# A PSUM-to-SBUF copy between the wide sums and the convolution of an LRU head

### What does this kernel compute?

```python
def _centred_depthwise_conv(x, w, b):
    y = lax.conv_general_dilated(
        x, w[:, None, :].astype(x.dtype), window_strides=(1,),
        padding=[(CONV_LEFT, CONV_W - 1 - CONV_LEFT)],
        dimension_numbers=('NWC', 'WIO', 'NWC'), feature_group_count=x.shape[-1])
    return y + b
...
def _bidir_rglru(xa, conv_w, conv_b, lru_wa, lru_ba, lru_wx, lru_bx, lru_lambda, h0_f, h0_b):
    xconv = _centred_depthwise_conv(xa, conv_w, conv_b)
    h_f = _rglru_scan(xconv, lru_wa[0], lru_ba[0], lru_wx[0], lru_bx[0], lru_lambda[0], h0_f, False)
    h_b = _rglru_scan(xconv, lru_wa[1], lru_ba[1], lru_wx[1], lru_bx[1], lru_lambda[1], h0_b, True)
    return h_f, h_b
```

### What was edited?

ACT gets a new task `empty`, which copies both banks to one SBUF tile `xa`. PE's next head waits for that copy. `tap` is one ACT instruction that reads `xa`, and the six instructions of `conv` read `xa`. The tile `xa` lies in the first half of `la`, so the copy waits for the scan of the head before in the first direction. The estimates that `plan` uses are changed as well.

```diff
--- before.py
+++ after.py
@@ -220,8 +220,9 @@
 def wide_jobs(g):
 
     h = g - GROUPS
-    jobs = [(("act", "tap", h), 1.3, [("dve", "scan", h - 2, 1), ("pe", "four")]),
-            (("dve", "conv", h), 3.8, [("act", "tap", h)])]
+    jobs = [(("act", "empty", h), 1.1, [("dve", "scan", h - 1, 0)]),
+            (("act", "tap", h), 0.9, [("act", "empty", h), ("dve", "scan", h - 2, 1), ("pe", "four")]),
+            (("dve", "conv", h), 3.2, [("act", "tap", h)])]
     for d in range(2):
         before = (h, 0) if d else (h - 1, 1)
         jobs += [(("pe", "gates", h, d), 2.6, [("dve", "conv", h), ("act", "four_out"), ("act", "gates", *before)]),
@@ -236,7 +237,7 @@
 
     if entry[0] == "wide":
         _, g, q = entry
-        return [] if q or g == GROUPS else [("dve", "conv", g - 1 - GROUPS)]
+        return [] if q or g == GROUPS else [("act", "empty", g - 1 - GROUPS)]
     _, p, c = entry
     what, j, _ = PANELS[p]
     before = [("act", "evacuate", p - 2)] if c == 0 else []
@@ -428,6 +429,7 @@
 
         lt, ld = (place(n, lru_at, [TALL], F32, 4 * TALL * (1 + i)) for i, n in enumerate(("lt", "ld")))
         la, lb = (place(n, lru_at, [2, TALL], F32, 4 * TALL * (3 + 2 * i)) for i, n in enumerate(("la", "lb")))
+        xa = la[:, 0, :]
         square_sum = place("square_sum", lru_at, [TALL + OWN], F32, 8 * kb)
         rstd = place("rstd", lru_at, [TALL + OWN], F32, 12 * kb)
         squares = place("squares", u_at, [SQUARES, TALL], F32, 4 * kb)
@@ -526,7 +528,8 @@
         evacuated, columns_ready, columns_used = sem("evacuated"), sem("columns_ready"), sem("columns_used")
         four_ready, four_out = sem("four_ready"), sem("four_out")
         pooled_ready = sem("pooled_ready")
-        tapped, conv_done, gate_ready, gate_out = sem("tapped"), sem("conv_done"), sem("gate_ready"), sem("gate_out")
+        emptied, tapped, conv_done = sem("emptied"), sem("tapped"), sem("conv_done")
+        gate_ready, gate_out = sem("gate_ready"), sem("gate_out")
         decayed, rooted, scanned = sem("decayed"), sem("rooted"), sem("scanned")
         lru_ready = sem("lru_ready")
         gated, merge_step, scaled = sem("gated"), sem("merge_step"), sem("scaled")
@@ -665,7 +668,7 @@
                 u = WIDE_BEFORE[entry]
                 if q == 0 and g > GROUPS:
 
-                    pe.wait_ge(conv_done, g - GROUPS)
+                    pe.wait_ge(emptied, g - GROUPS)
                 pe.wait_ge(lo_done, u + 1)
                 for i in range(4):
                     k = 4 * q + i
@@ -891,17 +894,24 @@
                     act.wait_ge(columns_used, p + 1)
                     act.activation(sq2[:, PT * j:PT * j + PT, :], x2[:, PT * j:PT * j + PT, :], ACT.Square).then_inc(sq_f_done, 1)
 
+            def empty(h):
+
+                act.wait_ge(wide_used, WIDE_BEFORE["wide", GROUPS + h, 3] + 1)
+                if h:
+                    act.wait_ge(scanned, 2 * h - 1)
+                for b, a, n in ((4, 0, T), (5, T, TC)):
+                    ins = act.activation(xa[:, a:a + n], bank[:, b, 0:n], ACT.Copy)
+                ins.then_inc(emptied, 1)
+
             def tap(h):
 
-                act.wait_ge(wide_used, WIDE_BEFORE["wide", GROUPS + h, 3] + 1)
+                act.wait_ge(emptied, h + 1)
                 act.wait_ge(four_ready, 1)
                 if h >= 2:
 
                     act.wait_ge(scanned, 2 * h - 2)
-                for b, a, n in ((4, 0, T), (5, T, TC)):
-                    ins = act.activation(xcv(h)[:, a:a + n], bank[:, b, 0:n], ACT.Identity,
-                                         bias=prm_of("conv_b", h, 1), scale=prm_of("conv_w", HEADS * CONV_LEFT + h, 1))
-                ins.then_inc(tapped, 1)
+                act.activation(xcv(h)[:, :], xa, ACT.Identity, bias=prm_of("conv_b", h, 1),
+                               scale=prm_of("conv_w", HEADS * CONV_LEFT + h, 1)).then_inc(tapped, 1)
 
             def gates(h, d):
                 n = 2 * h + d
@@ -949,6 +959,8 @@
                 elif what == "four_out":
                     act.wait_ge(four_ready, 1)
                     act.activation(four_own[:, :, :].rearrange("p g n -> p (g n)"), bank[:, 3, 0:GROUPS * OWN], ACT.Copy).then_inc(four_out, 1)
+                elif what == "empty":
+                    empty(*arg)
                 elif what == "tap":
                     tap(*arg)
                 elif what == "gates":
@@ -1167,9 +1179,9 @@
                 for k in shifted:
                     weight = prm_of("conv_w", HEADS * k + h, 1)
                     shift = k - CONV_LEFT
-                    for b, a, n in ((4, 0, T), (5, T, TC)):
+                    for a, n in ((0, T), (T, TC)):
                         first, end = max(0, -shift), n - max(0, shift)
-                        src, dst = bank[:, b, first + shift:end + shift], xcv(h)[:, a + first:a + end]
+                        src, dst = xa[:, a + first + shift:a + end + shift], xcv(h)[:, a + first:a + end]
                         ins = dve.scalar_tensor_tensor(dst, src, weight, dst, ALU.mult, ALU.add)
                     if k != shifted[-1]:
                         link(ins)
```

### Where does the old version spend its time?

How to read it: one execution, slowest core, us unless ns; L and a number is a source line. 1 busy time by engine, 2 the same in 40 slices (tenths; PEclk the granted TensorE clock), 3 DMA queues, 4 the chain that set the end, 5 groups by cost and what they waited for, 6 DMA issues and landing times.

```text
span 1087.0 us, 9718 instructions; the slowest of 8 cores (1061.9 to 1087.0 us)
## 1 busy us (share of the span) xinstructions
PE 946.3 (87%) x3778; PEld 446.1 (41%) x3778; DVE 378.6 (35%) x565; ACT 296.7 (27%) x468; POOL 0.2 (0%) x4
## 2 busy tenths in 40 slices
PE   3699988999699898998999589899988888878886
PEld 0245543566466465655633233333332222212222
DVE  2542236775886697687442111200000000000001
ACT  2421124525474653752732410110000000000000
POOL 0000000000000000000000000000000000000000
PEclk7668877888788787887888678788888888888889
DMA  9999999999999999999999999999999999999996
GB/s 292 339 291 277 290 279 315 331 340 340 323 344 328 340 331 328 346 308 341 340 311 344 342 325 346 342 336 344 333 346 342 336 344 344 332 343 344 343 334 212
DMA packets 54194, 355.14 MB, mean 327 GB/s; under 512 B 6020, under 2 KB 6661, under 8 KB 12805
## 3 DMA queue, kind: packets, MB, share of 16 engines
q1 hardware_dynamic: 52710, 352.17, 97.2%
q10 hardware_dynamic: 1440, 2.36, 0.7%
HBM read 353.98 MB, written 0.52 MB: 326 GB/s over the span
## 4 chain that ended last, share of the span: by engine, by line
DMA 44%; PE 43%; DVE 7%; issue 3%; ACT 2%; SPq 1%; DVEq 0%; ACTq 0%
PE bank L643 23%; DMA late_raw<-in_stream 22%; DMA w_raw<-in_stream 19%; PE bank L699 4%; PE bank L678 3%; DMA w_raw<-in_small 3%; PE bank L679 3%; PE bank L681 3%; DVE w_raw L1076 2%; PE bank L789 2%; PE bank L720 2%; PE bank L640 1%; PE bank L777 1%; DVE xcv_even L1173 1%; PE bank L721 1%
## 5 line engine op out<-in xcount | busy, mean ns | idle before, releaser
L1076 DVE SCALAR_TENSOR_TENSOR w_raw<-w_raw,c_row 128x2048 f32<-128x2048 f32 x64 | 145.1, 2285 | 64.2 <-DMA w_raw<-in_stream 64.2
L851 ACT ACTIVATE turned<-bank 128x512 f32<-128x512 f32 x66 | 39.3, 597 | 460.2 <-PE bank L643 386.2
L643 PE MATMUL bank<-w_raw,own_u 128*64 128x512 f32 x424 | 122.6, 722 | 7.6 <-DVE own_u L1226 3.1
L643 PE MATMUL bank<-late_raw,v_f 128*64 128x512 f32 x392 | 112.6, 713 | 16.8 <-DMA late_raw<-in_stream 9.4
L678 PE MATMUL bank<-u_hi,w_hi 128*128 128x512 f32 (+1 forms) x256 | 102.0, 399 | 19.6 <-DVE w_lo L1068 9.7
L643 PE MATMUL bank<-w_raw,c_cols 128*64 128x512 f32 x256 | 81.8, 781 | 27.8 <-DMA w_raw<-in_stream 27.8
L699 PEld LDWEIGHTS bank<-const,turned 128*128 128x128 f32 x512 | 74.1, 224 | 59.3 <-issue 58.9
L643 PE MATMUL bank<-w_raw,v_f 128*64 128x512 f32 x312 | 89.5, 708 | 9.9 <-ACT turned L851 6.2
L679 PE MATMUL bank<-u_lo,w_hi 128*128 128x512 f32 (+1 forms) x256 | 92.8, 380 | 0.0
L1123 DVE TENSOR_TENSOR hid<-silu_f,bank 128x256 f32<-128x256 f32 x11 | 4.6, 421 | 246.7 <-PE bank L699 246.7
L699 PE MATMUL bank<-const,turned 128*128 128x64 f32 x512 | 82.4, 313 | 1.5 <-issue 1.5
(11 more groups left out here) (188 smaller groups left out, 850.3 us busy)
## 6 DMA issues: line engine op xcount, KB each, us to landing
w_raw<-in_stream SPq DMA_DIRECT2D x225, 1024.0 KB, 15.7
late_raw<-in_stream SPq DMA_DIRECT2D x94, 1024.0 KB, 33.2
w_raw<-in_small SPq DMA_DIRECT2D x36, 256.0 KB, 13.9
x_all<-in_x_all SPq DMA_DIRECT2D x4, 1536.0 KB, 23.6
gate_w<-in_gate_weights ACTq DMA_DIRECT2D x8, 256.0 KB, 8.4
late_raw<-in_stream SPq DMA_DIRECT2D x1, 512.0 KB, 35.7
late_raw<-in_stream SPq DMA_DIRECT2D x2, 256.0 KB, 26.8
const<-in_const SPq DMA_DIRECT2D x1, 420.0 KB, 20.0
```

The costliest lines, as they stand in the source:

```text
L643: ins = pe.matmul(bank[half, p % 2, :], rows, raw(entry, i * PW, PW), start=k < 2, stop=k >= last_k - 1)
L851: act.activation(turned[:, p % 2, :], bank[:, p % 2, :], ACT.Copy).then_inc(evacuated, 1)
L1076: dve.scalar_tensor_tensor(src, src, 1.0, c_row[:, :], ALU.mult, ALU.mult, accum_out=mod2[:, a - G1, t:t + 1]).then_inc(ada_v_done, 1)
```

### How fast was the old version?

| what | value |
|---|---|
| time, median of 3 executions (lowest to highest) | 1071.8 us (1071.15 to 1074.4) |
| span of the profiled execution, slowest core (4) | 1087.0 us |
| spans of the eight cores in it | 1061.9 to 1087.0 us |
| PE busy | 946.3 us, 87% |
| DVE busy | 378.6 us, 35% |
| ACT busy | 296.7 us, 27% |
| transfers | 355.14 MB, mean 327 GB/s |
| share of the chain that ended last | DMA 44%, PE 43%, DVE 7%, issue 3%, ACT 2% |

### Did it help?

The edit cost 8.2% of the run time.

The changed kernel took 1158.5 us (median of 6, 1156.8 to 1163.2) against 1071.4 us before (1068.7 to 1074.4). The ratio is 1.0819, with a 95% interval of 1.0787 to 1.0851. It is 87 us slower.

The account below looks back on a forecast made before the run. The prediction took the DMA transfers to set the pace from 193 to 556 us, with PE, DVE and ACT having slack. Of PE's 10 us gain little reached the end: 1071.8 - 1.5 = 1070.3 us, range 1063 to 1076 us.

Parts of the forecast that it names:

- What sets the pace: From 193 to 556 us transfers set the pace; a PE wait costs time only where the queue runs dry.
- What leaves PE's wait and what comes in its place: At each head's start, about 3.7 us of DVE's convolution leaves PE's wait; ACT's copy of 1.3 us replaces it.
- The way to the other side: Reordered plan puts `empty` behind waiting work: some 1 us later a head, 3 us lost, 1077 us; slower had chance 0.17.
- The gain: At the heads' starts PE gets back some 10 us, of which little reaches the end: 1.5 us off the total.
- ACT's extra pass: One more ACT pass over 768 columns a head, about 1 us or 8 us in all, lying off the path.

### Why was the prediction wrong?

The main cause: the change also altered what the function `plan` is told, and from that it put the tasks into another order. A head's first wide entry had been said to need the convolution of the head before, and this name pulled convolution and gates to the start of each head. The change names the copy instead, and says of the copy that it needs the first scan of the head before. The plan then leaves gates, decay, roots and scan until the copy forces them, and puts them right ahead of it, where PE stands and waits. With the name of the convolution alone put back, and all else as changed, the kernel took 1.0015 (1.0003 to 1.0027) of the time before; the changed kernel on the same chip took 1.0798 (1.0727 to 1.0869) of it.

Point by point:

- *What sets the pace.* The prediction said that the stream of weights does, and that a wait of PE costs time only where it makes the stream run dry. This held. Between 250 and 750 us the changed kernel moved 30.9 MB less, 91 us at 341 GB/s, and the kernel became 87 us slower; the two profiled executions end 73.7 us apart, as that of the kernel before had lost some 12 us of its stream ahead of this stretch.
- *What leaves PE's wait and what comes in its place.* The prediction took 3.7 us of convolution out and put 1.3 us of copy in. As sizes of instructions these are near: the convolution's six took about 3.7 us as before, and the two of the copy took 0.87 us together. As the wait they are not. The step that failed is to price the new wait by the copy's own duration, with ACT free to do it at once. PE waited 59.7 us in six waits for it, five of them of 9 to 15 us, because gates, decay, roots and scan of earlier heads stood ahead of the copy. Where head 5 begins ACT was at them for 23.5 us, 6.45 us of it waiting for PE's gates, and DVE's scan took 4.9 us more.
- *The way to the other side.* The prediction saw that the plan orders the tasks anew and that the copy may stand behind work that itself waits. It gave this 1 us a head and 1077 us in all. The term was mis-sized by about ten times: PE waited 10 us on average in each of six waits, and, at the end of the heads, 43 us where there had been 11.9 us. The sign was seen, and the size was assumed and not worked out. The sum does not come out of its own terms either: 3 us lost on 1071.8 us make 1074.8 us, and the 1077 us that were written lie above the range of 1063 to 1076 us, though slower had a chance of 0.17. The two versions of the plan could have been laid side by side: in the new one seven tasks of ACT stand at the start of head 5, with the copy last, where the old one has one.
- *The gain.* The prediction expected PE to get back 10 us and 1.5 us of it to reach the end, a ratio of 0.9986. With the name of the convolution put back in the plan, PE's waits for the copy are 15.7 us in both queues, against 23.9 us for the convolution before, and 6.5 us in PE's own queue, against 9.9 us; so about a third of that wait goes away, some 3 us and not 10. Nothing of it reaches the end: the kernel took 1.0015 (1.0003 to 1.0027) of the time before, and 1.0011 (0.9988 to 1.0033) with the whole order of before. PE then waited longer for the low halves of the weights (52.8 us in both queues against 23.2 us). That the one wait passed into the other is argued from these sums, which come from profiles with different granted clocks, and not shown by a run.
- *ACT's extra pass.* It was said to lie off the path, and in the order of before it does: the pass over 768 columns takes 1.03 us, and the kernel with it in that order took 1.0011 of the time.

How the loss divides is less clear than where it comes from. With a tile of its own for the copy, so that it no longer waits for the scan, the new order takes 1.0442 (1.0355 to 1.0530) of the time before. With the plan also told that the copy needs no scan it takes 1.0393 (1.0290 to 1.0496), and then PE hardly waits for the copy (9.8 us in both queues, against 123.1 us). So about half of the 8.2% goes with the copy's wait for the scan in that order, and half is there without it; each of the two ratios rests on two executions, on another chip than the 8.2%. In the half that stays PE still has the 43 us of waits at the end of the heads, where the kernel before has 11.9 us; that these are most of it is not shown. In the order of before the copy's wait for the scan costs nothing that can be measured: 1.0011 with it and 1.0007 without. The parts do not add up by themselves; each is a price in a given order.

In the changed kernel ACT worked in the order of its list, even where a later task was ready. The Trainium skill, page "PSUM — Partial Sum Buffer", section "Engine vs sequencer instructions", states that the queues of ScalarE (ACT) and VectorE (DVE) are strict FIFO. The trace agrees for ACT: it sat idle for 16.25 us for a 256 KiB entry while gates whose matmuls had ended 14 us before stood behind it, and began them 0.5 us after the entry had come.

### What carries over to other kernels?

Where the order of work is computed from stated needs and estimates, a change of what an entry "needs" is a change of the whole order, and it has to be read as such: print the two orders and compare them before any duration is added up. A name in such a list may do a second job (here it pulled a chain of work forward), which is lost when it is replaced by a truer and weaker one. And a short instruction that another engine waits for can cost what stands ahead of it in its own queue, and not only what it takes itself.

### What did the runs show of the hardware?

- The kernel before took 1089.1 us on one chip, 1069.8 us on another, and 1071.4 us in the first set of runs; the chips are 1.8% apart. In the stretch from 750 to 1050 us, with the DMA engines at 1.00 busy on both, a kernel with the copy and the order of before moved 336 GB/s on the first, and the kernel with the one name put back 341 GB/s on the second, 1.5% apart. For a kernel that the stream sets the pace of, this would be most of the difference; it is read from one core of each.
- TensorE's granted clock did not set the pace in the last part of the kernel. From 750 to 1050 us it was 0.99 of full speed (2.4 GHz for nearly all of it) with the one name put back, with PE busy for 208.64 us, and 0.81 in the profile of the kernel before, with PE busy for 254.73 us, and both moved 341 GB/s.
- The convolution's instructions took a median of 610 ns from PSUM and 613 ns from SBUF; by shape, 749 and 751 ns for 128x511 and 473 and 478 ns for 128x255. The copy did not shorten them.
- A change of ACT's table costs 1.28 us and shows nothing behind it: the load at 421.94 us ended at 423.22 us, and the next instruction began at 423.24 us. Nor does it show a gap ahead: the load at 412.54 us began 0.03 us after the instruction before it. The Trainium skill, page "ScalarE: Activation LUTs", section "What ACT_TABLE_LOAD costs", gives 1283 ns for the load, which the trace confirms, and about 1380 ns of drain beside it, which does not appear on either side of these loads.
